# Hybrid attention and gMLP layer on eight cores: norm weights as columns, mixing in features by tokens

## The edit

- The unit lists now hold the four w_out units of y_a before those of y_b, in the transfers and on TensorE.
- ln_g, ln_b and norm_a are each read as 4 rows of 128 values (512 B a row) into one tile vec_row of 12 partitions; TensorE turns it into 12 columns, which DVE copies. norm_final is read as 2 rows of 512 values behind load 24 too; a product with a 2 by 128 selector spreads it over the partitions, behind turn(0), and ACT copies it to norm_f.
- The mixing swaps its operands: gelu(z), normalised without ln_g and ln_b, is the stationary operand, so the result has features on partitions and tokens in columns. ln_g then acts per partition on u, and what ln_b and b_spatial add is a tile shift, made of the column sums of the mixing weights (a product with ones) times ln_b plus b_spatial spread by another product with ones.
- u gets its gelu earlier on ACT, with an Exp table load behind it, and four transposes on TensorE.
- The result is stored over two queues: 192 columns of each half from ACT's, 320 from SP's.

```diff
--- before.py
+++ after.py
@@ -57,9 +57,9 @@
 for _f in range(4):
+    _unit("a", _f)
+for _f in range(4):
     _unit("b", _f)
-for _f in range(4):
-    _unit("a", _f)
...
@@ -371,9 +381,11 @@
                 if r == 24:
-                    sp.dma_start(ln_g[:, :], t["ln_g"].partition_broadcast(P)).then_inc(rows_landed, 16)
-                    sp.dma_start(ln_b[:, :], t["ln_b"].partition_broadcast(P)).then_inc(rows_landed, 16)
-                    sp.dma_start(norm_a[:, :], t["norm_a"].partition_broadcast(OWN)).then_inc(rows_landed, 16)
+                    for n, name in enumerate(("ln_g", "ln_b", "norm_a")):
+                        sp.dma_start(vec_row[4 * n:4 * n + 4, :], t[name].rearrange("(f p) -> f p", p=P))\
+                          .then_inc(rows_landed, 16)
+                    sp.dma_start(final_row[:, :], t["norm_final"].rearrange("(s n) -> s n", s=2))\
+                      .then_inc(rows_landed, 16)
...
@@ -381,15 +393,12 @@
                         sp.dma_start(xres[own, :], t["x_own"][:, part]).then_inc(xres_landed, 16)
-                        sp.dma_start(norm_f[own, :], t["norm_final"][part].partition_broadcast(OWN))\
-                          .then_inc(final_landed, 16)
-            sp.wait_ge(fin_by_act, 1)
             for s in range(2):
-                sp.dma_start(t["out"][:, s * HALF:(s + 1) * HALF], out_row[s * OWN:(s + 1) * OWN, :])\
+                sp.dma_start(t["out"][:, s * HALF + BY_ACT:(s + 1) * HALF], out_row[s * OWN:(s + 1) * OWN, BY_ACT:])\
                   .then_inc(out_landed, 16)
-            sp.wait_ge(out_landed, 32)
+            sp.wait_ge(out_landed, 64)
...
@@ -436,19 +445,19 @@
+            pool.wait_ge(smalls_landed, 48)
+            pool.tensor_tensor(b_diag, ident[0:OWN, 0:OWN].unsqueeze(1).broadcast_to([OWN, GROUPS, OWN]),
+                               b_sp[0:OWN, :].unsqueeze(2).broadcast_to([OWN, GROUPS, OWN]), ALU.mult)\
+                .then_inc(b_diag_ready, 1)
             pool.tensor_tensor(rs_z, ms_z, half[:, 0:1], ALU.pow).then_inc(z_rs, 1)
-            pool.wait_ge(rows_landed, 48)
-            pool.wait_ge(u_gelu, 1)
-            pool.tensor_tensor(norm_a[:, :], u_act, norm_a[:, :], ALU.mult).then_inc(u_gained, 1)
-            pool.wait_ge(mix_ready, 1)
-            pool.tensor_tensor(u_act, mixed_row, u_act, ALU.mult).then_inc(ya_whole, 1)
...
@@ -517,6 +526,9 @@
             a.activation(q_row[0:OWN, :], ps[OWN:P, 1, :], ACT.Copy, scale=rs_x[OWN:P, 5:6]).then_inc(q_row_ready, 1)
+            a.wait_ge(u_done, 1)
+            a.activation(u_act[0:OWN, :], ps[0:OWN, 1, :], ACT.Gelu_apprx_tanh, scale=rs_x[0:OWN, 4:5]).then_inc(u_gelu, 1)
+            a.preload_act_table(ACT.Exp)
...
@@ -531,12 +543,8 @@
             a.activation(z_act[:, :], ps[:, 2, :], ACT.Gelu_apprx_tanh, scale=rs_x[:, 3:4]).then_inc(z_gelu, 1)
-            take_turned(0)
-            take_turned(1)
-            a.wait_ge(k_ready, PAIRS)
-            a.activation(u_act, ps[0:OWN, 1, :], ACT.Gelu_apprx_tanh, scale=rs_x[0:OWN, 4:5]).then_inc(u_gelu, 1)
-            take_turned(2)
-            take_turned(3)
+            for f in range(PAIRS):
+                take_turned(f)
...
@@ -549,13 +557,9 @@
             square_yb(0)
+            a.wait_ge(ya_ready, 1)
+            a.activation(ya_sq, ya.unsqueeze(2).broadcast_to([P, 4, 2, OWN]), ACT.Square).then_inc(ya_sq_ready, 1)
             square_yb(1)
-            a.wait_ge(ya_turned, 1)
-            a.activation(yaT[:, :, :], ps[:, 5, 0:4 * OWN].rearrange("p (f n) -> p f n", f=4), ACT.Copy)\
-             .then_inc(yaT_ready, 1)
-            a.wait_ge(mixed, 1)
-            a.wait_ge(ya_whole, 1)
-            a.activation(ya_sq, u_act, ACT.Square, accum_out=ss_a[0:OWN]).then_inc(ya_ss, 1)
...
@@ -579,7 +583,12 @@
-            for b in range(FBLOCKS):
+            take_rows(0)
+            silu(0)
+            a.wait_ge(final_spread, 1)
+            a.activation(norm_f[:, :], ps[:, 3, :], ACT.Copy).then_inc(final_ready, 1)
+            for b in range(1, FBLOCKS):
...
@@ -587,7 +596,11 @@
             a.wait_ge(gained, 1)
-            a.activation(out_row[:, 0:256], out_row[:, 0:256], ACT.Copy, scale=rs_3).then_inc(fin_by_act, 1)
+            a.activation(out_row[:, 0:BY_ACT], out_row[:, 0:BY_ACT], ACT.Copy, scale=rs_3).then_inc(fin_by_act, 1)
+            a.wait_ge(fin_by_act, 1)
+            for s in range(2):
+                a.dma_start(t["out"][:, s * HALF:s * HALF + BY_ACT], out_row[s * OWN:(s + 1) * OWN, 0:BY_ACT])\
+                 .then_inc(out_landed, 16)
...
@@ -648,6 +662,10 @@
+            dve.wait_ge(rows_turned, 1)
+            dve.tensor_copy(vecT, ps[:, 3, 256:268]).then_inc(vec_ready, 1)
...
@@ -679,18 +697,36 @@
+            def wide(gains):
+                return gains.unsqueeze(2).broadcast_to([P, 4, OWN])
+            dve.wait_ge(vec_ready, 1)
+            dve.wait_ge(shift_made, 1)
+            for s in range(2):
+                rows = slice(s * OWN, (s + 1) * OWN)
+                own = ps[rows, 1, :].rearrange("p (f s n) -> p f s n", f=4, s=2)[:, :, s, :]
+                dve.tensor_tensor(shift[rows, :, :], own, bT[rows, :].unsqueeze(2).broadcast_to([OWN, 4, OWN]),
+                                  ALU.mult).then_inc(shift_step, 1)
+            dve.wait_ge(shift_step, 2)
+            for s in range(2):
+                rows = slice(s * OWN, (s + 1) * OWN)
+                own = ps[rows, 0, :].rearrange("p (f s n) -> p f s n", f=4, s=2)[:, :, s, :]
+                dve.tensor_tensor(shift[rows, :, :], own, shift[rows, :, :], ALU.add).then_inc(shift_step, 1)
+            dve.wait_ge(u_turned, 1)
+            uT = ps[:, 3, 256:512].rearrange("p (f n) -> p f n", f=4)
+            dve.tensor_tensor(u_g[:, :, :], uT, wide(gT), ALU.mult).then_inc(u_ready, 1)
+            dve.wait_ge(shift_step, 4)
+            dve.tensor_tensor(u_shift[:, :, :], uT, shift[:, :, :], ALU.mult).then_inc(u_ready, 1)
             dve.bn_aggr(mv_z, st_z).then_inc(z_var, 1)
-            dve.wait_ge(rows_landed, 48)
             dve.wait_ge(z_var, 1)
-            dve.scalar_tensor_tensor(out=z_act[:, :], in0=z_act[:, :], scalar=mv_z[:, 0:1], in1=ln_g[:, :],
-                                     op0=ALU.subtract, op1=ALU.mult).then_inc(z_step, 1)
             dve.wait_ge(z_rs, 1)
-            dve.wait_ge(z_step, 1)
-            dve.scalar_tensor_tensor(out=z_act[:, :], in0=z_act[:, :], scalar=rs_z, in1=ln_b[:, :],
-                                     op0=ALU.mult, op1=ALU.add).then_inc(z_step, 1)
+            dve.tensor_scalar(z_act[:, :], z_act[:, :], mv_z[:, 0:1], rs_z, ALU.subtract, ALU.mult).then_inc(z_step, 1)
...
@@ -705,31 +741,31 @@
             dve.wait_ge(mixed, 1)
-            dve.tensor_tensor(mixed_row.rearrange("p (g d) -> p g d", g=GROUPS),
-                              ps[0:OWN, 2, :].rearrange("p (g d) -> p g d", g=GROUPS),
-                              b_sp[0:OWN, :].unsqueeze(2).broadcast_to([OWN, GROUPS, GD]), ALU.add)\
-               .then_inc(mix_ready, 1)
-            dve.wait_ge(u_gained, 1)
-            dve.wait_ge(mix_ready, 1)
-            dve.tensor_tensor(ya, mixed_row, norm_a[:, :], ALU.mult).then_inc(ya_ready, 1)
+            dve.wait_ge(u_ready, 2)
+            dve.tensor_tensor(ya, ps[:, 6, 0:4 * OWN].rearrange("p (f n) -> p f n", f=4), u_g[:, :, :], ALU.mult)\
+               .then_inc(ya_step, 1)
+            dve.wait_ge(ya_step, 1)
+            dve.tensor_tensor(ya, ya, u_shift[:, :, :], ALU.add).then_inc(ya_ready, 1)
+            dve.wait_ge(ya_ready, 1)
+            dve.tensor_tensor(yaT[:, :, :], ya, wide(aT), ALU.mult).then_inc(yaT_ready, 1)
...
@@ -751,14 +787,14 @@
-            dve.wait_ge(final_landed, 32)
+            dve.wait_ge(final_ready, 1)
-            dve.tensor_scalar(out_row[:, 256:512], out_row[:, 256:512], rs_3, None, ALU.mult).then_inc(fin_by_dve, 1)
+            dve.tensor_scalar(out_row[:, BY_ACT:], out_row[:, BY_ACT:], rs_3, None, ALU.mult).then_inc(fin_by_dve, 1)
...
@@ -842,6 +878,10 @@
                       .then_inc(rs_spread, 1)
+                    pe.wait_ge(rows_landed, 64)
+                    pe.wait_ge(k_taken_dve, 2)
+                    pe.transpose(ps[:, 3, 256:268], vec_row[:, :], ident[0:12, 0:12]).then_inc(rows_turned, 1)
+            u_last.then_inc(u_done, 1)
...
@@ -863,20 +903,36 @@
             pe.wait_ge(q_row_ready, 1)
-            pe.wait_ge(k_taken_dve, 2)
+            pe.wait_ge(vec_ready, 1)
             project_z(range(2, 4))
+            pe.wait_ge(u_gelu, 1)
             pe.wait_ge(q_ready, 2)
+            for f in range(4):
+                part = slice(f * P, (f + 1) * P)
+                last = pe.transpose(ps[:, 3, 256 + f * OWN:256 + (f + 1) * OWN], u_act[low, part], ident[low, low])
+            last.then_inc(u_turned, 1)
             project_z(range(6, KT))
-            for f in range(PAIRS):
-                turn_prob(f)
+            turn_prob(0)
+            turn_prob(1)
+            pe.wait_ge(wsp_masked, 1)
```

(79 more changed lines are left out.)

62 lines of the change are left out of this document (28 added, 34 removed).

## The program it belongs to

```
h = rms_norm(x, norm_mix);  q, k, v, u, z = split(h @ w_in)         # 512 features each
y_b = moba_attention(q, k, v, rel_bias)                             # 8 heads of 64
u = gelu(u);  z = layer_norm(gelu(z), ln_g, ln_b)                   # norm over 512 features
s[t, d] = sum over s' <= t of w_spatial[g, t, s'] * z[s', d] + b_spatial[g, t]    # chunks of 128, group g of 64 features
y_a = u * s
x = x + concat(rms_norm(y_b, out_norm_b), rms_norm(y_a, out_norm_a)) @ w_out
x = x + (silu(h @ w_gate) * (h @ w_up)) @ w_down                    # h = rms_norm(x, norm_ffn), 2816 wide
return rms_norm(x, norm_final)
```

## Where the time went without the edit

| what | value |
|---|---|
| median of 3 runs | 188.36 us (187.16 to 191.08) |
| time of the profiled execution | 188.77 us |
| its span, first to last instruction of the slowest core (core 7) | 187.0 us |
| spans of the eight cores | 182.7 to 187.0 us |
| TensorE, VectorE, ScalarE, GpSimd busy | 86%, 25%, 20%, 16% of the span |
| bytes moved by one core's transfers | 53.68 MB, mean 287 GB/s |

### Profiler output for the unedited kernel

How to read it: one execution, slowest core, us unless ns; L and a number is a source line. 1 busy time by engine, 2 the same in 40 slices (tenths; PEclk the granted TensorE clock), 3 DMA queues, 4 the chain that set the end, 5 groups by cost and what they waited for, 6 DMA issues and landing times.

```text
span 187.0 us, 1847 instructions; the slowest of 8 cores (182.7 to 187.0 us)
## 1 busy us (share of the span) xinstructions
PE 160.2 (86%) x690; PEld 82.2 (44%) x690; DVE 46.4 (25%) x90; ACT 37.7 (20%) x62; POOL 30.4 (16%) x35
## 2 busy tenths in 40 slices
PE   0899999999999999949989999999969965867560
PEld 0478888888885234547423332433303422211110
DVE  2545315542522424777040000100000100010011
ACT  2244314221025113693210002101100100210011
POOL 2210565992102000042110000000000000000001
PEclk9999888998999999999999998998896999999997
DMA  5999999999899999999999999999999999999402
GB/s 137 229 318 336 301 305 327 323 315 302 160 225 223 302 300 241 388 321 321 329 323 320 330 342 330 320 344 341 314 328 291 310 330 349 332 328 327 155 9 56
DMA packets 18324, 53.68 MB, mean 287 GB/s; under 512 B 2723, under 2 KB 3276, under 8 KB 18316
## 3 DMA queue, kind: packets, MB, share of 16 engines
q1 hardware_dynamic: 17376, 53.13, 90.4%
q10 hardware_dynamic: 940, 0.44, 1.3%
HBM read 53.30 MB, written 0.27 MB: 287 GB/s over the span
## 4 chain that ended last, share of the span: by engine, by line
PE 46%; issue 43%; DVE 3%; ACT 2%; DMA 2%; POOL 1%; POOLq 0%; SPq 0%; DVEq 0%
PE ps L769 8%; PE ps L770 8%; PE ps L771 8%; PE ps L903 4%; PE ps L836 4%; PE ps L848 3%; DMA prob<-in_w_in 2%; PE ps L954 2%; PE ps L854 1%; PE ps L790 1%; PE ps L796 1%; PE ps L885 1%; DVE z_act L692 1%; PE ps L799 1%; DVE prob L661 1%
## 5 line engine op out<-in xcount | busy, mean ns | idle before, releaser
L954 PE MATMUL ps<-raw,near 128*64 128x512 f32 (+1 forms) x60 | 27.8, 603 | 3.0 <-issue 1.3
L956 PE MATMUL ps<-raw,near 128*64 128x512 f32 (+1 forms) x60 | 28.0, 606 | 0.0
L954 PEld LDWEIGHTS ps<-raw,near 128*64 128x64 f32 x60 | 7.9, 144 | 20.0 <-issue 20.0
L769 PE MATMUL ps<-w_hi,h 128*128 128x512 f32 x32 | 13.7, 427 | 0.0
L770 PE MATMUL ps<-w_lo,h 128*128 128x512 f32 x32 | 13.6, 424 | 0.0
L771 PE MATMUL ps<-w_hi,h 128*128 128x512 f32 x32 | 13.5, 422 | 0.0
L455 POOL TENSOR_TENSOR small<-small 128x1 f32<-128x1 f32 x1 | 0.5, 548 | 79.6 <-DVE small L758 79.6
L903 PE MATMUL ps<-raw,ln_g 128*64 128x512 f32 x20 | 10.6, 657 | 3.3 <-DMA raw<-in_w_down 3.3
L954 PE MATMUL ps<-late,near 128*64 128x512 f32 (+1 forms) x24 | 9.9, 548 | 2.9 <-DMA late<-in_w_up 2.1
L769 PE MATMUL ps<-h,w_hi 128*128 128x512 f32 x28 | 11.4, 408 | 0.0
L770 PE MATMUL ps<-h,w_hi 128*128 128x512 f32 x28 | 11.4, 407 | 0.0
(11 more groups left out here) (182 smaller groups left out, 272.1 us busy)
## 6 DMA issues: line engine op xcount, KB each, us to landing
raw<-in_w_down SPq DMA_DIRECT2D x18, 512.0 KB, 18.5
raw<-in_w_in SPq DMA_DIRECT2D x16, 512.0 KB, 17.8
raw<-in_w_gate SPq DMA_DIRECT2D x10, 512.0 KB, 19.4
raw<-in_w_up SPq DMA_DIRECT2D x10, 512.0 KB, 20.1
raw<-in_w_out SPq DMA_DIRECT2D x8, 512.0 KB, 20.3
raw<-in_w_gate SPq DMA_DIRECT2D x5, 384.0 KB, 16.7
raw<-in_w_up SPq DMA_DIRECT2D x5, 384.0 KB, 16.6
late<-in_w_gate SPq DMA_DIRECT2D x3, 512.0 KB, 18.9
```

The costliest lines, as they stand in the source:

```text
L769: pe.matmul(dst, st[0], mv[0], start=start, stop=False)
L954: g_last = pe.matmul(ps[low, bank, 0:n * P], h2[:, k, :], g[:, cols], start=k == 0, stop=k == KT - 1)
L956: u_last = pe.matmul(ps[high, bank, 0:n * P], h2[:, k, :], u[:, cols], start=k == 0, stop=k == KT - 1)
```

## Forecast, written ahead of the run

Transfers were taken to bound the kernel: core 7's 187.0 less 2.8 (bytes) and 5.6 (dips) is 178.6; slowest core 178.7, plus 1.8 around it 180.5, less 0.4 for the median 180.1 us; range 177.5 to 184.0.

## Timing with the edit

New time over old: 0.9596, so faster.

The changed kernel takes 181.06 us (median of 4 runs, 180.03 to 182.76) against 187.76 of the kernel before in the same comparison; its ratio is 0.9596, 95% interval 0.9541 to 0.9652. Some executions of either kernel run in a slower state, with a lower granted clock on one die, and each ratio in this document is estimated from the others alone, so that it need not be the quotient of two medians (here 0.964). The profiled execution took 180.03 us, of which 178.2 are the span; around it lie 1.8 us, as before.

What follows compares the result with a forecast made beforehand.

Steps and rivals of the forecast that it cites:

- The bound: Whole kernel: the queue of transfers sets the end; last w_down unit loaded at about 171.5 us, TensorE still waiting for w_down.
- The cause of the dips: Transfer rate falls at 46.8 to 60.8 and 70.1 to 74.8 us: blamed on row reads for 64 or 128 partitions; chance 0.78.
- The argument from the cores: Cores 0, 2, 7, 44 to 82 us: losses of 2.9, 4.3, 6.1 us against 325 GB/s explain nearly all their spread.
- The bytes: Transfer queue: 0.92 MB of row reads removed, worth 2.8 us at 325 GB/s.
- The stall: Transfers from 44 to 82 us: all but 0.5 us of the dip goes, 5.6 of 6.1 us on core 7.
- the signs: Profile after: every core at 310 GB/s or more from 44 to 82 us, no slice under 280 before the end.
- The small tables: First batch of transfers: tables and the core's own x keep 0.5 us; rival that they make the dips, 185.6 us, chance 0.07.
- The bytes-only rule: HBM sharing by bytes alone, about 358 GB/s a core: removed 0.92 MB worth 2.6 us, the dips nothing.
- The middle: TensorE and DVE before the feed-forward part: mixing starts 1.3 us later (0 to 2.5), covered by the wait for transfers.
- What TensorE has in hand: Feed-forward part: nearly 19 us spare before; the change takes 8.4 and 2.9, leaving 7 to 8 us.
- the two rivals in which the clock decides: TensorE becomes the bound: lower granted clock, 180.4 to 184.0 us, chance 0.08; near 1.2 GHz, 192.4 us, chance 0.03.
- The output: Stores over two queues at the end: between a gain and a loss of 0.5 us, taken as 0.

Runs made afterwards that it cites:

- a_other_rows: Changed kernel with the five reads put back at the same bytes and queue places, each partition reading a row of its own: 184.74 us, ratio 0.977 to the kernel before.
- a_rows_back: Changed kernel with the five old row reads put back into the same two queue places, into idle tiles: 189.30 us, ratio 1.000 to the kernel before.

## Afterwards

### Why the prediction was right, and which of its steps missed

**The bound.** Held. The end moved with the transfers (last weight load 171.10, forecast about 171.5), TensorE kept waiting for w_down (13.9 us in 10 waits on core 5), and 6.0 us of idle work on TensorE cost nothing that could be told.

**The cause of the dips.** Both dips come of the row reads: they went with them and came back with them. For the first, the reason held too: the pair that differs in the source address alone has 1.000 against 0.977, and 271 against 315 GB/s. For the second it did not: I took norm_final's two reads for the same thing, one row read many times, and with rows of their own the dip stays (309 and 310 GB/s). The change removes these reads as well, so the forecast did not depend on it; that this half of the reason was wrong and its effect right is luck.

**The argument from the cores.** I showed three cores. For all eight, the spans less the loss against 325 GB/s are 179.3 to 181.0 us, 1.7 apart where the spans are 4.3 apart, so the dips account for more than half of the spread, not nearly all of it. Cores 1 and 6 had the deepest dips (266 GB/s) and did not end last. And the changed kernel's cores lie up to 3.5 us apart without any dip.

**The sizes.** The bytes: forecast 2.8 us, measured 3.5 (0.977 - 0.959), in which some of the second dip is included. The stall: forecast 5.6 on the slowest core, measured 4.4. Each is good to 1.5 us, so neither miss is clear of the noise. Together 7.9 us by the ratios where 8.4 was forecast. I had put the whole deficit against 325 GB/s down to the rows; but this stretch runs below 325 without any: at 322 on core 7 of the changed kernel, which is 38 x (325 - 322)/325 = 0.4 us that was never there to be gained, and 0.9 us at the 317 of cores 0 and 5. The 0.5 I had set aside for the tables and x is about that. The predicted median was 180.1, measured 181.06; the slowest core 178.7, measured 178.2. Of the signs, 310 GB/s or more on every core came; that no slice would be under 280 missed by one (279).

**The small tables.** This step missed. I kept 0.5 us of the dip for them and the core's own x; taken from the kernel before, the tables alone were worth 1.1% or 2.1 us (0.4 to 1.8%). In the changed kernel they are still read, and turning them into rows brought nothing that can be measured. The forecast came out without this cost having gone into it, and the runs don't say why that did no harm.

**The bytes-only rule.** The Trainium skill's HBM Reference (Specifications) gives a core about 358 GB/s; by that, an estimate, the row reads would have cost 2.6 us. a_other_rows agrees with that way of counting within its noise (3.5 us, give or take 1.5, for rows of their own), and a_rows_back does not (7.9). The rate itself is not reached here: outside the dips these cores move 317 to 327 GB/s over a stretch.

**The middle.** Forecast: the mixing 1.3 us later (bounds 0 and 2.5); by the distance from q's copy it is 2.0. By the clock it is earlier, 83.57, not the 1 to 2 us later than 84.13 that I gave as a sign, because the copy of q came 2.6 us sooner. The statistics of z start 3.4 us later by that distance, where I had 2.5: the products with ones took 2.1 us and not 1.7, and I had left the four u transposes (0.5 us) out of this path. Feed-forward part 1.8 to 2.0 later; measured 1.7. The wait of attend for shift came as said (0.93 us at L941). The two table loads and the gelu of u end at 67.84, 2.6 us ahead of the first exp, covered as said.

**What TensorE has in hand.** Forecast 7 to 8 us, measured 11 to 15. I took the clock of 0.95 from the trace of before, which is 3 us of the forecast, and added 2.9 us to a start of 98.14; after 82 us the granted clock of core 5 was 1.00, and it reached the feed-forward part at 97.25. This only made the cover thicker, and the two rivals in which the clock decides got no chance to speak: even core 2, at 0.90, ended level.

**The output.** Forecast 0; the tails in the traces agree within 0.1 us, and the medians neither confirm nor contradict.

### What to carry to other kernels

A weight row copied to 64 or 128 partitions by the queue that also carries the weights costs more than its bytes: here five such reads, 0.92 MB, took 7.9 us, of which the repeated reading of one address was 4.4, all of it in the first three as far as the traces tell. Load such a row once, as a few partitions, and spread it on an engine with idle time, or let the layout turn it into a per-partition column. Before believing a mean rate, look for slices in which the engines are fully busy and the bytes are few, and compare cores, all of them: a dip whose depth explains most of the spread between them is likely on the path. And test each dip by itself: the two here look alike in the slices, and only the first came of reading one row many times.

### What the runs showed of the hardware that I had not expected

- 32 readers of a row still seem expensive: 0.990 of before, against 0.977 with rows of their own and 1.000 with 64 or 128 readers; the nine transfers more may have a part in it.
- norm_final's reads for 64 partitions, beside the core's own x, hold the rate at 309 GB/s from 62 to 82 us when they read one row and at 310 when they read rows of their own; without them it is 320 to 322.
- Tables of a few KB in packets of 16 and 32 bytes cost 2.1 us (0.9 to 3.3) while the row reads were in the queue beside them.
- With a granted clock of 0.90 instead of 1.00 on TensorE (core 2 against core 0 after the change, 82 to 172 us) its busy time was 6.5 us longer, and the span 0.3 us.
